# The second norm's rows: turned by TensorE and ScalarE, or from the fifth block on by transposing DMAs of SyncE's queue

## What was changed

`TURN = 4`: for blocks 0 to 3 all stays. For blocks 4 to 15 `ta` and `tac` are gone; SyncE issues, as soon as `hst` is written, one transposing DMA of 128 x 1024 bf16 from `hst` to `h2e`/`h2T`, with two semaphores in turn, and the scores, the reuse of `hst` by `ha` and `sqf` wait on those. In SyncE's program it stands at the head of a round, ahead of the store of `x2` and the load of later rows.

```diff
--- before.py
+++ after.py
@@ -166,6 +166,7 @@
 
         pb = buf("pb", [128, 2, D], BF16, R_ZP)
         NEAR = 5
+        TURN = 4
         h2e = buf("h2e", [128, 2, 8, 128], BF16, 104 * K)
         pbe = buf("pbe", [128, 2, D], BF16, 108 * K)
 
@@ -226,6 +227,7 @@
         s_x = [sem("s_x%d" % s) for s in range(11)]
         l_id, l_gr, l_sm, l_sm2, l_sel, l_wsm, l_cb = (sem(n) for n in (
             "l_id", "l_gr", "l_sm", "l_sm2", "l_sel", "l_wsm", "l_cb"))
+        s_h2 = [sem("s_h2%d" % i) for i in range(2)]
         l_gm, l_g1, l_g2, l_g3, l_g4 = (sem(n) for n in ("l_gm", "l_g1", "l_g2", "l_g3", "l_g4"))
 
         p_g0, p_tx, p_glu, p_hs, p_cv, p_zt, p_conv, p_b, p_nt, p_out = (sem(n) for n in (
@@ -308,7 +310,7 @@
         TO += [("n", 0, c) for c in range(4)] + [("n", 1, c) for c in range(4)]
         TFB = {7: 0, 8: 1, 9: 2, 10: 3}
         for i in range(NB + 3):
-            if 2 <= i < NB + 2:
+            if 2 <= i < NB + 2 and i - 2 < TURN:
                 TO.append(("a", i - 2))
             if 3 <= i < NB + 3:
                 TO.append(("p", i - 3))
@@ -384,6 +386,9 @@
 
         def xtile(n):
             return xt[XL[n][0]][:, :]
+
+        def turned(i):
+            return s_h2[i % 2], 16 * ((i - TURN) // 2 + 1)
 
         def tm_slot(n):
             return n // 16 if n < 32 else 0
@@ -568,7 +573,10 @@
 
             def scores(i):
                 p = pair(("s", i))
-                q.wait_ge(a_ta, i + 1)
+                if i < TURN:
+                    q.wait_ge(a_ta, i + 1)
+                else:
+                    q.wait_ge(*turned(i))
                 q.wait_ge(a_A, 4)
                 q.wait_ge(d_A, 4)
                 for n in range(2):
@@ -752,7 +760,7 @@
             pv(0)
             nf = 0
             for i in range(4, NB + 3):
-                if i < NB + 2:
+                if i - 2 < TURN:
                     ta(i - 2)
                 if i < NB:
                     outproj(i)
@@ -906,7 +914,8 @@
                     x, out = xtile(("r", B)), jk[:, :]
                 else:
                     q.wait_ge(*loaded(("f", B)))
-                    q.wait_ge(p_ta, NB)
+                    q.wait_ge(*turned(NB - 2))
+                    q.wait_ge(*turned(NB - 1))
                     q.wait_ge(p_t3, B - 1)
                     x, out = xtile(("f", B)), hst[B % 2][:, :]
                 e.activation(out=out, in_=x, func=AF.Square, scale=1.0 / 32.0,
@@ -1039,7 +1048,7 @@
             a_ev(2)
             a_ev(4)
             for i in range(NB + 4):
-                if 3 <= i < NB + 2:
+                if 3 <= i < TURN + 2:
                     tac(i - 2)
                 if i - 1 in TFB:
                     t3c(TFB[i - 1])
@@ -1206,7 +1215,10 @@
             def ha(i):
                 q.wait_ge(o_r, RI[("a", i)])
                 if i >= 3:
-                    q.wait_ge(p_ta, i - 2)
+                    if i - 3 < TURN:
+                        q.wait_ge(p_ta, i - 2)
+                    else:
+                        q.wait_ge(*turned(i - 3))
                 e.tensor_scalar(out=hst[i % 3][:, :], in0=xtile(("r", i)), scalar1=rst(("a", i))[1], scalar2=None,
                                 op0=MUL).then_inc(d_ha, 1)
 
@@ -1611,6 +1623,12 @@
             q.wait_ge(d_A, 4)
             e.dma_start(out=G2[:], in_=gain_d[GN_FFPRE]).then_inc(l_g2, 16)
             for i in range(4, NB + 4):
+                if TURN <= i - 1 < NB:
+                    q.wait_ge(d_ha, i)
+                    q.wait_ge(p_sc, i - 2)
+                    q.wait_ge(p_A, 8)
+                    q.wait_ge(p_B, 8)
+                    e.dma_start_transpose(out=h2_of(i - 1), in_=hst[(i - 1) % 3][:, :]).then_inc(s_h2[(i - 1) % 2], 16)
                 q.wait_ge(d_x, GDN[("p", 16 + i - 4)])
                 store(("x2", i - 4), x2_d[i - 4])
                 if 7 <= i + 2 < NB:
```

## What the kernel has to compute

```
# x (1, 16384, 1024) f32, mem (1, 256, 1024); rmsnorm(x, g) = x * rsqrt(mean(x^2) + 1e-6) * g
mem_n = rmsnorm(mem, mem_norm_g)
x = x + rmsnorm(mixer(rmsnorm(x, mix_pre_g)), mix_post_g)        # projection, two convolutions, projection
h = rmsnorm(x, xa_pre_g)                                         # <- the second norm
q, k, v = h @ w_q, mem_n @ w_k, mem_n @ w_v                      # 4 heads of 256
x = x + rmsnorm(softmax(q k^T / 16) v @ w_o, xa_post_g)
h = rmsnorm(x, ffn_pre_g)
x = x + rmsnorm((silu(h @ w_gate) * (h @ w_up)) @ w_down, ffn_post_g)
```

## Where the time went without the edit

| | |
|---|---|
| time, median of 3 runs | 889.35 us (889.27 to 889.87) |
| the profiled execution: its time | 887.51 us |
| its span, slowest core | 886.0 us (cores: 880.0 to 886.0) |
| granted TensorE clock, mean of a core | 0.995 to 0.998 |
| PE (TensorE matmuls) busy | 854.5 us, 96% |
| DVE (VectorE) busy | 392.2 us, 44% |
| ACT (ScalarE) busy | 305.8 us, 35% |
| hardware-descriptor DMA queue (SyncE) | 50.24 MB, 16.5% of the 16 engines' span |
| software-descriptor DMA queue (GpSimd) | 36.01 MB, 24.0% |
| chain of waits that ended last | PE 90%, of it L415 (the matmul helper) 86%, L425 (the transpose helper) 4% |

### One profiled run, no edit

One profiled execution on the slowest core, in us unless ns is written; L12 is line 12 of the kernel. 1 busy time (PEld: TensorE's weight loads), 2 busy tenths in 40 slices (PEclk: granted clock), 3 DMA queues, 4 the chain that ended last, 5 costly groups with the idle time before them and its releaser, 6 DMA issues.

```text
span 886.0 us, 13561 instructions; the slowest of 8 cores (880.0 to 886.0 us)
## 1 busy us (share of the span) xinstructions
PE 854.5 (96%) x4804; PEld 427.7 (48%) x4804; DVE 392.2 (44%) x567; ACT 305.8 (35%) x639; POOL 126.5 (14%) x262
## 2 busy tenths in 40 slices
PE   4889999999999999999999999999999999999996
PEld 2554565665444444444444444444444444444442
DVE  2448348747667777776522222331323312311222
ACT  3355322263556766554323112331113311211111
POOL 3134002100322322222210000000100000000000
PEclk9999999999999999999999999999999999999998
DMA  8768009976961324217999223100230101300011
GB/s 193 221 142 168 27 13 166 166 133 109 237 152 51 95 62 154 96 49 149 205 200 211 45 95 119 48 24 1 73 143 24 48 1 72 113 8 0 1 47 72
DMA packets 21716, 87.12 MB, mean 98 GB/s; under 512 B 2929, under 2 KB 2929, under 8 KB 20498
## 3 DMA queue, kind: packets, MB, share of 16 engines
q0 software_dynamic: 7488, 36.01, 24.0%
q1 hardware_dynamic: 14162, 50.24, 16.5%
HBM read 103.38 MB, written 16.78 MB: 136 GB/s over the span
## 4 chain that ended last, share of the span: by engine, by line
PE 90%; issue 2%; ACT 2%; DVE 2%; DMA 1%; POOL 1%; POOLq 0%; DVEq 0%; ACTq 0%
PE pp L415 86%; PE pp L425 4%; DMA ident_s<-ident 1%; DVE hs L1088 1%; DVE xc L1088 1%; ACT jk L882 1%; ACT jk L889 0%; ACT jk L912 0%; ACT pbe L932 0%; POOL st L1433 0%; ACT pb L932 0%; DVE tm L1091 0%; DVE hT L1109 0%; ACT jk L799 0%; DVE pT L1238 0%
## 5 line engine op out<-in xcount | busy, mean ns | idle before, releaser
L415 PE MATMUL pp<-h3a,wgu 128*128 128x512 bf16 x704 | 154.2, 379 | 0.0
L415 PE MATMUL pp<-h3b,wgu 128*128 128x512 bf16 x704 | 152.9, 379 | 0.0
L1091 DVE TENSOR_TENSOR actb<-pp,sg 128x512 bf16<-128x512 f32 x83 | 57.3, 691 | 194.2 <-PE pp L415 194.1
L1091 DVE TENSOR_TENSOR tm<-pp,G 128x512 f32<-128x512 f32 x96 | 65.0, 689 | 122.4 <-PE pp L415 110.0
L882 ACT ACTIVATE jk<-pp 128x512 bf16<-128x512 f32 x96 | 57.6, 600 | 165.2 <-PE pp L415 155.0
L415 PE MATMUL pp<-wda,actb 128*128 128x512 bf16 x512 | 113.1, 379 | 0.0
L947 ACT ACTIVATE sg<-pp 128x512 f32<-128x512 f32 x83 | 49.4, 597 | 180.9 <-PE pp L415 180.9
L415 PEld LDWEIGHTS pp<-h3b,wgu 128*128 128x128 bf16 x704 | 68.7, 98 | 82.1
L415 PEld LDWEIGHTS pp<-h3a,wgu 128*128 128x128 bf16 x704 | 68.5, 98 | 80.4
L415 PEld LDWEIGHTS pp<-wda,actb 128*128 128x128 bf16 x512 | 50.1, 98 | 60.4
L1425 POOL TENSOR_SCALAR st<-st 128x1 f32<-128x1 f32 x48 | 19.5, 407 | 360.4 <-ACT jk L882 360.3
(11 more groups left out here) (138 smaller groups left out, 881.8 us busy)
## 6 DMA issues: line engine op xcount, KB each, us to landing
xd<-x SPq DMA_DIRECT2D x28, 512.0 KB, 5.6
wgu<-w_gu POOLq DMA_DIRECT2D x22, 512.0 KB, 16.2
xc<-x SPq DMA_DIRECT2D x16, 512.0 KB, 5.0
x<-xc SPq DMA_DIRECT2D x16, 512.0 KB, 4.0
out<-xd SPq DMA_DIRECT2D x16, 512.0 KB, 2.7
wda<-w_dn POOLq DMA_DIRECT2D x4, 1024.0 KB, 25.1
xa<-x SPq DMA_DIRECT2D x6, 512.0 KB, 10.9
xb<-x SPq DMA_DIRECT2D x6, 512.0 KB, 5.9
```

The costliest lines, as they stand in the source:

```text
L415: return e.matmul(out, lhsT=lhsT, rhs=rhs, start=k == 0, stop=k == n - 1)
L1091: return e.tensor_tensor(out=out, in0=in0, in1=in1, op=op)
```

## Forecast, written ahead of the run

TensorE's instruction stream was taken to set the pace, 11.25 us a block, with the transposing DMAs hidden. Sum: 889.35 - 5.4 (twelve transpose groups) + 0.5 (longer wait behind the blocks) = about 884.5 us, range 882.5 to 897.

## On the chip

Change in run time: +1.4%.

| | before | with the change |
|---|---|---|
| time, median (before: runs taken beside it) | 889.61 us (889.27 to 890.14, 4 runs) | 902.03 us (900.52 to 903.37, 4 runs) |
| ratio, 95% interval | | 1.0139 (1.0121 to 1.0156): 1.4% slower |
| span of the slowest core in the profile | 886.0 us | 901.8 us (cores: 888.8 to 901.8) |
| granted TensorE clock, mean of a core | 0.995 to 0.998 | 0.986 to 0.994 |
| SyncE's DMA queue | 50.24 MB | 53.38 MB |

The account below looks back on a forecast made before the run.

Parts of the forecast that it names:

- it is issued well ahead of the store and the load of its round, which have slack: SyncE's queue, each block: the added transposing DMA goes ahead of that round's store and load; 4 to 7 us, hidden.
- the time limit, 8.35 us: Each block: normed rows ready at 346.45, scores reading them 0.45 us before 355.25, leaving the DMA about 8.35 us.
- The estimate of 4 to 7 us from issue to landing: Transposing DMA of each block: 4 to 7 us, hidden; nearest row, 512 KB stores on the same queue, 3.4 us.
- The net saving, 12 x 0.45 us of transposes less 0.5 us: TensorE, twelve blocks: 5.4 us of transposes leave the path; 0.5 us given back in a longer wait behind the blocks.
- The wait behind the blocks: TensorE after the blocks: its 1.3 us wait for a normed row block, loaded in 28.0 us, grows; 0.5 us taken off.
- The last two DMAs, feared late: End of the blocks: the last two transposing DMAs meet weight loads and may land late, for one or two us.
- The way to a slower kernel: Twelve rounds: DMA exceeds the limit, say 10.5 us, giving 909 us; strongest way to the other side; slower overall 0.31.
- a ring of 10.8 + 2.1 us: Each of twelve rounds: ha, DMA, scores and the rest in a ring, 10.8 + 2.1 us instead of 11.25.

## Looking back

### Why the prediction was wrong

The forecast was 884.5 us, from the removal of 12 x 0.45 us of TensorE's transposes, with the new transfers hidden; it came out at 902.03 us against 889.61 us.

- **What failed: "it is issued well ahead of the store and the load of its round, which have slack".** The prediction counted the time limit, 8.35 us from the writing of the normed rows to the scores that read them, from the writing on, as if SyncE issued the transposing DMA then. The description of the change says so too ("as soon as `hst` is written"), and for these blocks it does not hold. SyncE's program is in order, and in four rounds it stood at that moment in the round before, in a wait for the third norm's rows of an older block (made from the tile that the next 512 KB load overwrites). For block 5 the rows were ready at 285.13 us and the DMA was issued at 291.01 us: 5.9 of the 8.35 us were gone, and the 2.4 us left are less than even the shortest landing, 2.7 us. For blocks 6 to 8 it was 10.3 to 15.0 us. The wait was in the program before (four times, 50.0 us in all), where only a load that nobody missed stood behind it.
- **Main cause.** In blocks 5 to 8 the transposing DMA is issued behind that wait and right behind the load. Late issue and a landing of 4.4 to 7.0 us together overran the limit by 2.55 to 5.30 us: 14.9 us of TensorE's waits, plus 6.1 us in which it ran matmuls at the clock's lower level after three of the waits, less 5.4 us saved, is 15.6 of the 15.8 us by which the spans of the slowest cores differ. With the DMAs of these four blocks moved ahead of the wait, and nothing else changed, the kernel took 883.92 us and TensorE did not wait for them at all.
- **How the two parts share it.** With the DMAs of blocks 5 to 8 kept behind the wait but put ahead of the load, the kernel took 888.4 us. With those four ahead of the wait and a load put right ahead of five later DMAs, which have no such wait, the five landed in 5.1 us, nobody waited, and the kernel took 885.5 us. So a late issue alone costs about 4.5 us, a load ahead alone nothing that stands clear of the intervals (and it was tried on later blocks), and the two together 18.1 us (902.0 against 883.9). They compound since the wait closes a ring: the third norm's rows, the transposing DMA, the scores, the product with `Bm`, the transposes that free the third norm's tile, the next rows for it. Whatever the landing takes more is added to each turn, and delays the next issue too.
- **The estimate of 4 to 7 us from issue to landing was itself about right,** and on the safe side: mostly 2.8 us with nothing right ahead, 4.4 to 7.0 us behind a load on the slowest core. The Trainium skill ("DMA: Bandwidth & Descriptors", "Latency and other measured facts") gives 261 GB/s for a transposing DMA whose middle dimension is not contiguous, by which 0.26 MB would take about 1 us, an estimate. The trace does not contradict that: of the 2.8 us 1.2 us are the issue, and the packets of one that went alone all fell within 1.7 us; but it is the whole time from issue to landing that the limit is spent on.
- **The net saving, 12 x 0.45 us of transposes less 0.5 us, fits:** with the four DMAs ahead of the wait the kernel took 883.92 us, 0.9931 of before (0.9907 to 0.9956). That is 6.2 us less, with an interval of about 4 to 8 us, where 4.9 us were forecast. The wait behind the blocks for a row block on the crowded queue grew as said, from 1.3 to 2.1 us on the slowest cores and from 1.2 to 1.9 us in the mean of the eight. The last two DMAs, feared late, kept nobody waiting, though the last one landed after 4.4 to 6.0 us.
- **The way to a slower kernel was mis-drawn:** 909 us were to come from a landing above the limit, say 10.5 us, in all twelve blocks, in a ring of 10.8 + 2.1 us whose terms stand in no row. No transposing DMA in any profile took longer than 7.5 us to land; there was a ring, but through SyncE's wait, in four blocks only, and with turns of 14.5 to 19.4 us.

### What to carry to other kernels

When work moves onto a queue that runs in order, list every wait that stands ahead of its new place, in the round before too, and count the time limit from the last of them, not from when the data are ready. A wait that costs nothing today is free only because nothing urgent stands behind it. Put the transfer that an engine waits for ahead of waits and bulk transfers that have slack; here that order alone is worth 18 us, 2% of the kernel.

### What the runs showed of the hardware

- A transposing DMA of 128 x 1024 bf16 from SBUF to SBUF takes 1.22 us of SyncE's queue to issue, where a 512 KB load or store takes mostly 0.32 to 0.39 us. With no load in the 3 us ahead of it, it landed in 2.7 to 2.8 us in most cases and in up to 5.1 us in others; the last of the loop took 4.4 to 6.3 us.
- Put 0.4 to 0.9 us behind a 512 KB load on the same queue it landed in 3.9 to 7.5 us (72 DMAs on eight cores, in the changed kernel and in the one with the load ahead and no wait). The packet records show why it is late to start: behind the load at 290.53 us, the DMA issued at 291.01 us had no packet under 512 B before 293.4 us, when 55 of the load's larger packets had gone. The one that went alone, issued at 283.32 us, had all of its 1056 small packets between 284.1 and 285.8 us. What orders the packets so is not shown.
- TensorE's granted clock, in the changed kernel: after idle stretches of 2.55, 4.01 and 5.30 us the next sixteen matmuls took 5.14, 5.14 and 6.17 us instead of 3.45, and after one of 3.09 us they took 3.45 us. With the transposing DMA behind the wait but ahead of the load there was one idle stretch of 2.56 us, and the granted clock stayed at 1.00. Over 329 to 336 us of the changed kernel it was 0.59 of the full one, 2.4 GHz, so for most of it at the level of 1.2 GHz. So the length of a wait did not alone decide whether the clock fell. The Trainium skill ("TensorE: Matmul & The Clock Gate", "What's actually happening") has two states, 1.2 GHz for an idle engine and 2.4 GHz for a busy one. The trace agrees in kind: in this loop the granted clock fell only at idle stretches, and behind that of 2.55 us the weight loads of the slow part stand 0.43 us apart (297.57, 298.00, 298.43 us), twice the 0.22 us of a matmul at the full clock.
